# Moving one adaLN chunk, a reciprocal and a fold, and splitting the bias adds, in a two-layer hybrid attention trunk

## What was changed

Chunk 7 of layer 0 leaves its place beside chunk 6 and joins chunks 8 and 9; all three are now consumed by PE ahead of the last quarter of the output projection. ACT does its two logarithms back to back and copies `swq` after them. Three wide bias adds become twelve adds of one head each. PE does `ssd` and chunk 6 ahead of the sw scores. DVE does the epsilon add and reciprocal for `ssd` ahead of the mla softmax, and scales the df outputs before it normalises mla; ACT's square root comes before the mla exponentials. The fold of the norm's scale with the modulation comes before layer 0's first norm.

```diff
--- before.py
+++ after.py
@@ -62,7 +62,7 @@
 
 FIRST_ADA = (0, 2, 1, 3)
 EARLY_ADA = [(4, 5), (10, 11)]
-LATE_ADA = (8, 9)
+LATE_ADA = (7, 8, 9)
 FFN_ADA = [(0, 10), (0, 11)] + [(1, c) for c in range(10)]
 WOUT_ORDER = (1, 2, 3, 0)
 HALVES = 2 * PER_EXPERT
@@ -155,7 +155,7 @@
         ada(l, *EARLY_ADA[l])
         win(l, "sbq", "sbk", "sbv", "swq", "swkv")
         if l == 0:
-            ada(l, 6, 7)
+            ada(l, 6)
         s.extend(("wout", l, i) for i in WOUT_ORDER)
         if l == 0:
             ada(l, *LATE_ADA)
@@ -234,7 +234,7 @@
         w(l, "swkv")
         m(("av", l, "df", 1), ("ssd", l))
         if l == 0:
-            ada(0, 6, 7)
+            ada(0, 6)
         m(("av", l, "sb", 0), ("av", l, "sb", 1))
         m(("av", l, "sw", 0), ("av", l, "sw", 1))
         m(("av", l, "mla", 0), ("av", l, "mla", 1))
@@ -961,14 +961,14 @@
                     act.wait_ge(lg_full if c else lg_half, gcount(l, "sb") if c else hfcount(l, "sb"))
                     then(A(sA[:, half(c)], lg[:, 2 * c:2 * c + 2, :].rearrange("p a b -> p (a b)"), ACT.Abs))
                     then(A(sA[:, half(c)], sA[:, half(c)], ACT.Exp, scale=-1.0))
-                A(sA[:, half(0)], sA[:, half(0)], ACT.Ln, bias=1.0).then_inc(sb_log, 1)
-                copy_proj("swq")
-                A(sA[:, half(1)], sA[:, half(1)], ACT.Ln, bias=1.0).then_inc(sb_log, 1)
+                for c in range(2):
+                    A(sA[:, half(c)], sA[:, half(c)], ACT.Ln, bias=1.0).then_inc(sb_log, 1)
 
                 def weigh(c):
                     act.wait_ge(sb_arg, 2 * l + c + 1)
                     A(sA[:, half(c)], sA[:, half(c)], ACT.Exp).then_inc(ex_full if c else ex_half, 1)
 
+                copy_proj("swq")
                 av(l, "df", 0)
                 turned_heads(l, "df", 1)
                 weigh(0)
@@ -983,15 +983,14 @@
                 A(tmp[:, 1, :], b, ACT.Copy, scale=1.0 / HD).then_inc(misc_free, 1)
                 if l == 0:
                     ada(0, 6)
-                    ada(0, 7)
                 av(l, "sb", 0)
                 av(l, "sb", 1)
                 exps_half(l, "sw", sinks=True)
                 av(l, "sw", 0)
                 av(l, "sw", 1)
-                exps_half(l, "mla")
                 act.wait_ge(dn_inv, l + 1)
                 A(tmp[:, 1, :], tmp[:, 1, :], ACT.Sqrt).then_inc(dn_rs, 1)
+                exps_half(l, "mla")
                 if l:
                     for h in range(EARLY_SPLITS):
                         high(0, h)
@@ -1028,10 +1027,9 @@
                     act.wait_ge(misc_full, full_of[("av", 0, "mla", 1)])
                     for h in range(F_SPLITS):
                         f_high(h)
-                    for c in LATE_ADA[:-1]:
+                    for c in LATE_ADA:
                         ada(0, c)
                     root(0, [0])
-                    ada(0, LATE_ADA[-1])
                     xt(0, 1, tokens_high)
                 else:
                     root(0, [0])
@@ -1334,10 +1332,10 @@
 
             def finish_biases():
                 dve.wait_ge(bias_in, 16 * 2 * H * NT)
-                every = lambda m: m.unsqueeze(1).to_broadcast([P, H, NT * T])
-                V.tensor_tensor(bias_df[:], bias_df[:], every(mask[:]), ALU.add)
-                then(V.tensor_tensor(far, far, mask[:], ALU.add))
-                then(V.tensor_tensor(bias_sw[:], bias_sw[:], every(far), ALU.add))
+                for dst, m in ((bias_df, mask[:]), (bias_sw, mask[:]), (bias_sw, far)):
+                    for h in range(H):
+                        ins = V.tensor_tensor(dst[:, h, :], dst[:, h, :], m, ALU.add)
+                    then(ins)
 
                 then(V.tensor_scalar(bias_sw[:, :, P:T], bias_sw[:, :, P:T], NEG, None, ALU.add))
 
@@ -1494,7 +1492,6 @@
                 negate()
                 meanwhile(6)
                 normalise(l, "df1", 5 * l + 2, neg_lam=nl)
-                meanwhile(7)
 
                 for c in range(2):
                     dve.wait_ge(sb_log, 2 * l + c + 1)
@@ -1524,26 +1521,28 @@
                     softmax_half(l, "sw", c, HD ** -0.5, bias_sw[:, 2 * c:2 * c + 2, :], sinks=True)
                 for c in range(2):
                     normalise_half(l, "sw", c, 5 * l + 4, sinks=True)
+                dve.wait_ge(misc_free, use_of[("ssd", l)] + 1)
+                then(V.tensor_scalar(tmp[:, 1, :], tmp[:, 1, :], RMS_EPS, None, ALU.add))
+                V.reciprocal(tmp[:, 1, :], tmp[:, 1, :]).then_inc(dn_inv, 1)
                 dve.wait_ge(pt_full, hcount(l, "sb", 3))
                 for c in range(2):
                     softmax_half(l, "mla", c, (HD + ROPE) ** -0.5, mask[:].unsqueeze(1).to_broadcast([P, 2, 512]))
-                dve.wait_ge(misc_free, use_of[("ssd", l)] + 1)
-                then(V.tensor_scalar(tmp[:, 1, :], tmp[:, 1, :], RMS_EPS, None, ALU.add))
-                V.reciprocal(tmp[:, 1, :], tmp[:, 1, :]).then_inc(dn_inv, 1)
-                for c in range(2):
-                    normalise_half(l, "mla", c, 5 * l + 5)
                 dve.wait_ge(dn_rs, l + 1)
                 for c in range(2):
                     ins = V.scalar_tensor_tensor(oT(6 + c), oT(6 + c), gdf[:, l:l + 1],
                                                  tmp[:, 1, T * c:T * c + T], ALU.mult, ALU.mult)
                 ins.then_inc(df_out, 1)
+                for c in range(2):
+                    normalise_half(l, "mla", c, 5 * l + 5)
                 for c in LATE_ADA:
                     meanwhile(c)
                 if l:
                     for h in range(EARLY_SPLITS):
                         low(0, h)
 
-                if l:
+                if l == 0:
+                    fold(0, 0, 1, 9)
+                else:
                     fold(2, 1, 1, 9)
                 dve.wait_ge(misc_free, use_of[("av", l, "mla", 1)] + 1)
 
@@ -1556,7 +1555,6 @@
                 y_half = lambda t, i: lg[:, 2 * t + i, :]
                 layer_norm(l, 0, y_half, mixed_done)
                 if l == 0:
-                    fold(0, 0, 1, 9)
                     for t in range(NT):
                         turned(0, 1, t)
                         if t == 0:
@@ -2087,13 +2085,11 @@
                 turn_heads(l, "df", 1)
                 project(l, "swkv", [(True, 0, P), (False, P, P)])
                 values(l, "df", 1, proj["dfv"], lambda h: HD * h)
-                copied(("win", l, "swkv"))
-                scores(l, "sw", proj["swq"], proj["swk"], HD, pair, pair)
                 b = bank(("ssd", l))
                 copied(("av", l, "df", 1))
                 mm(b, cst[:, C_BLK:C_BLK + P], tmp[:, 0, :], start=True, stop=True).then_inc(misc_full, 1)
                 chunk(6)
-                chunk(7)
+                scores(l, "sw", proj["swq"], proj["swk"], HD, pair, pair)
                 for c in range(2):
                     wait_probs(l, "sb", c)
                     apply(l, "sb", c, proj["sbv"], lambda h: HD * h)
@@ -2129,11 +2125,10 @@
                 for c in range(2):
                     wait_probs(l, "mla", c)
                     apply(l, "mla", c, vm, lambda h: HD * h)
-                for c in LATE_ADA[:-1]:
+                for c in LATE_ADA:
                     chunk(c)
                 copied(("av", l, "mla", 1))
                 output(WOUT_ORDER[-1])
-                chunk(LATE_ADA[-1])
                 xt(l, 1)
                 if l == 0:
                     swiglu()
```

## The computation

```python
mod = (cond @ w_ada[layer] + b_ada[layer])[:, None, :]
sh_m, sc_m, g_m, sh_f, sc_f, g_f = jnp.split(mod, 6, axis=-1)
h = x * (1.0 + sc_m) + sh_m
proj = h @ w_in[layer]
o_mla = _mla(...)              # softmax over latent q, k
o_swa = _swa(...)              # window, sinks, relative bias
o_sb = _stick_breaking(...)    # exp(log_sigmoid(z) + reversed cumsum), s < t
o_df = _diff_attention(...)    # two softmax maps, then an RMS norm per head
mix = jnp.concatenate([o_mla, o_swa, o_sb, o_df], -1) @ w_out[layer]
x = _layernorm(ALPHA * x + (1.0 + g_m) * mix, ...)
h = x * (1.0 + sc_f) + sh_f
f = _swiglu(h, ...) if layer == 0 else _moe(h, ...)
x = _layernorm(ALPHA * x + (1.0 + g_f) * f, ...)
```

## The kernel as it stood

| what | value |
|---|---|
| time, median of 3 | 1369.42 us (1366.45 to 1373.24) |
| profiled execution | 1373.24 us, span 1371.4 us |
| PE / DVE / ACT busy | 95% / 82% / 62% |
| chain of waits, by engine | PE 78%, DVE 12%, DMA 3%, ACT 3% |
| mean granted PE clock | 0.984 |
| layer 0's mixing tail, 132 to 158 us | PE 22.1 us of 26, granted clock 0.74 |
| DVE idle before layer 0's first norm | 8.98 us |
| DVE idle before layer 1's first norm | 15.55 us |

### One profiled run, no edit

One profiled execution on the slowest core, in us unless ns is written; L12 is line 12 of the kernel. 1 busy time (PEld: TensorE's weight loads), 2 busy tenths in 40 slices (PEclk: granted clock), 3 DMA queues, 4 the chain that ended last, 5 costly groups with the idle time before them and its releaser, 6 DMA issues.

```text
span 1371.4 us, 18961 instructions
## 1 busy us (share of the span) xinstructions
PE 1302.3 (95%) x6550; PEld 1054.9 (77%) x6551; DVE 1131.0 (82%) x1327; ACT 855.1 (62%) x1223; POOL 56.0 (4%) x81
## 2 busy tenths in 40 slices
PE   5998989999998999899999999999999999999996
PEld 3686549999876874578888888888888888888774
DVE  6779668988963766589988898898898889888996
ACT  2425544444443365477877877878878778778773
POOL 0420010000000000000000000000000000000100
PEclk9999899999999999899999999999999999999998
DMA  9996268998873542389999999999999999999960
GB/s 346 318 369 224 97 221 276 320 321 324 297 264 92 205 134 63 124 305 335 371 384 401 377 378 369 374 375 365 384 363 373 385 360 377 383 363 380 386 265 32
DMA packets 208252, 414.12 MB, mean 302 GB/s; under 512 B 10872, under 2 KB 68632, under 8 KB 208192
## 3 DMA queue, kind: packets, MB, share of 16 engines
q1 hardware_dynamic: 200848, 391.93, 80.0%
q0 software_dynamic: 6336, 20.26, 4.4%
q10 hardware_dynamic: 1008, 1.13, 0.3%
HBM read 407.52 MB, written 7.88 MB: 303 GB/s over the span
## 4 chain that ended last, share of the span: by engine, by line
PE 78%; DVE 12%; DMA 3%; ACT 3%; POOL 2%; issue 1%; SPq 1%; DVEq 0%; ACTq 0%
PE lg L2203 11%; PE lg L2205 11%; PE lg L2204 10%; PE misc L2204 6%; PE misc L2203 6%; PE misc L2205 6%; PE lg L2113 3%; PE misc L1886 3%; PE lg L1974 3%; PE lg L1973 3%; PE lg L1975 3%; DVE w_lo L1347 3%; PE lg L1989 1%; PE lg L1988 1%; PE lg L1990 1%; DMA ring<-in_w_ada 1%
## 5 line engine op out<-in xcount | busy, mean ns | idle before, releaser
L1347 DVE TENSOR_TENSOR w_lo<-ring,w_hi 128x1024 fp32r<-128x1024 f32 x528 | 616.6, 1220 | 60.6 <-ACT w_hi L897 60.2
L897 ACT ACTIVATE w_hi<-ring 128x1024 fp32r<-128x1024 f32 x528 | 526.6, 1060 | 24.9 <-PE lg L2205 13.9
L2203 PE MATMUL lg<-w_hi,h_hi 128*128 128x512 f32 (+1 forms) x768 | 292.3, 381 | 4.6 <-DVE w_lo L1347 4.5
L2205 PE MATMUL lg<-w_hi,h_lo 128*128 128x512 f32 (+1 forms) x768 | 287.6, 374 | 0.0
L2204 PE MATMUL lg<-w_lo,h_hi 128*128 128x512 f32 (+1 forms) x768 | 287.1, 374 | 0.0
L2203 PEld LDWEIGHTS lg<-w_hi,h_hi 128*128 128x128 f32 x768 | 144.7, 188 | 34.2 <-DVE w_lo L1347 4.8
L2205 PEld LDWEIGHTS lg<-w_hi,h_lo 128*128 128x128 f32 x768 | 144.3, 188 | 28.2
L2204 PEld LDWEIGHTS lg<-w_lo,h_hi 128*128 128x128 f32 x768 | 144.4, 188 | 25.8
L2203 PE MATMUL misc<-w_hi,a_hi 128*128 128x512 f32 x352 | 141.6, 402 | 0.0
L2204 PE MATMUL misc<-w_lo,a_hi 128*128 128x512 f32 x352 | 139.5, 396 | 0.0
L2205 PE MATMUL misc<-w_hi,a_lo 128*128 128x512 f32 x352 | 138.7, 394 | 0.0
(11 more groups left out here) (368 smaller groups left out, 1644.9 us busy)
## 6 DMA issues: line engine op xcount, KB each, us to landing
ring<-in_moe_w_gate SPq DMA_DIRECT2D x88, 1024.0 KB, 6.4
ring<-in_moe_w_up SPq DMA_DIRECT2D x88, 1024.0 KB, 6.4
ring<-in_moe_w_down SPq DMA_DIRECT2D x88, 1024.0 KB, 5.4
ring<-in_w_ada SPq DMA_DIRECT2D x48, 1024.0 KB, 8.0
ring<-in_w_in SPq DMA_DIRECT2D x18, 1024.0 KB, 11.0
ring<-in_ffn_w_gate SPq DMA_DIRECT2D x11, 1024.0 KB, 6.5
ring<-in_ffn_w_up SPq DMA_DIRECT2D x11, 1024.0 KB, 6.5
ring<-in_ffn_w_down SPq DMA_DIRECT2D x11, 1024.0 KB, 6.2
```

The source lines that it names most:

```text
L897: A(w_hi[:, h % SPLITS, :], half_slot(ring, h), ACT.Copy).then_inc(hi_ready, 1)
L1347: V.tensor_tensor(half_slot(w_lo, h), half_slot(ring, h), w_hi[:, h % SPLITS, :].bitcast(F32), ALU.subtract).then_inc(lo_ready, 1)
L2203: mm(out_, hi, wh[:, c0:c0 + n], start=first, stop=False)
L2205: ins = mm(out_, lo, wh[:, c0:c0 + n], start=False, stop=last)
```

## A guess before measuring

Bound by one serial chain between PE, DVE and ACT in the mixing sub-layers. Layer 0: -2 + 3.8 + 6.3 - 1.8 = +6.3, about +7 with the clock; layer 1 +5.3; sum +12.3, from 1369.4 to 1382 us, range 1375 to 1388.

## On the chip

New time over old: 1.0176, so slower.

The changed kernel took 1392.62 us (median of 4 executions, 1391.69 to 1393.65) against 1371.33 us for the kernel before in the same comparison: 21.3 us more. Over all of its 13 executions (1390.03 to 1397.35 us) the ratio is 1.0176, 95% interval 1.0153 to 1.0199. The median of these 13 is 1394.1, so a difference to 1392.62 could as well be read some 1.5 us larger. The profiled execution took 1390.03 us, its span is 1388.2 us, 16.8 more than that of the profile before: here the lowest time of the changed kernel's 13 stands beside the highest of the four of the kernel before. The direction was forecast, the size was not: 1382 with a top of 1388.

The account below looks back on a forecast made before the run.

Parts of the forecast that it names:

- the reciprocal: DVE's epsilon add and reciprocal ahead of the mla logits' read: each layer's projection starts 3.8 us later, without slack.
- the clock: PE's low clock: layer 0's sum rises from +6.3 to about +7 us; possibly 3 more before the last projection quarter.
- the new order of the sum of squares and the sw scores: On PE, sw scores behind the sum of squares, which waits for an ACT copy: +1.5 us in layer 1.
- The wait for chunk 9: Layer 0 tail: DVE's sum waits for PE to consume chunk 7; +6.3 us before the last projection, possibly 3 more.
- The head and the sw scores: Layer 0 head: one chunk's matmuls gone, sum of squares first on PE; 1 to 4 us off, likely 2.
- the saving of chunk 7's work: Layer 0 head: eight DVE passes, about 6 us, leave the place before the stick-breaking scans, which end about 1.2 us earlier.
- The twelve narrow bias adds: Layer 0 head, DVE: twelve 128x512 adds at about 0.62 us replace 5.2 us, +2.2 us.
- the earlier fold: Layer 0 tail: the fold ahead of the norm gives back 1.8 us.
- The way in which the kernel might have come out faster: Shorter PE idle before sw scores keeps clock high, chunk 9's wait shorter, reciprocal overlaps in layer 1: near 1366; faster 0.05.

## Afterwards

### Why the prediction had the direction right and the size wrong

The main cause of the measured loss is what stands ahead of the output projection on DVE: the epsilon add and the reciprocal (0.42 + 3.35 us), put between the sw and the mla softmax, in both layers. With these put back, together with the square root and the scaling that hang on them, the changed kernel fell from 1392.6 to 1381.6 us, 11.0 of the 21.3 us lost. Two smaller causes make up the rest. With chunk 7 consumed by PE before the third quarter of the projection it fell by 5.9, with the sw scores ahead of the sum of squares by 5.7, and with all three it took 1369.3 us, the time of the kernel before (ratio 0.9994, 0.9975 to 1.0013). Each difference is uncertain by some 3 us. The steps of the prediction that failed are the clock, which it booked at under 1 us, and the new order of the sum of squares and the sw scores, which it held for a small cost inside a gain.

**The reciprocal: place right, price too low.** The prediction said that the projection overwrites the banks that the mla softmax reads, that there was no slack (the read ended at 157.7 us, the projection started at 157.82), and that each layer's projection starts 3.8 us later. The trace agrees: PE idled 4.27 and 4.28 us there instead of 0.61 and 0.60. But it priced the delay alone, 7.6 us for both layers. Behind the 4.3 us of idle PE also stood at the low clock, so the projections took 22.53 and 23.31 us instead of 20.84, another 4.2 us.

**The wait for chunk 9: right, a little short.** It said that DVE's sum of chunk 9 must wait until PE has consumed chunk 7 from the same accumulator, that PE would do so only after mla, and that this puts 6.3 us, perhaps 3 more for the clock, before the last quarter. DVE waited 12.38 us, PE 5.35, and with chunk 9's slow matmuls the stretch from the start of the late chunks to the last quarter grew from 0.91 to 8.99 us, so by 8.1. The last quarter took 9.08 us instead of 7.11. With chunk 7 consumed earlier 5.9 us came back, less than the trace's 10, in part because PE then idled longer (2.98 us instead of 1.56) before the transposes behind the projection.

**The head and the sw scores: the sign was wrong in sum.** The prediction expected the head of layer 0, up to the sb values, to end 2 us earlier, 1 to 4, and the new order of sum of squares and sw scores to cost 1.5 us in layer 1: together half a microsecond saved. In the two traces the head of layer 0 got 1.4 us shorter (59.8 to 58.4), though with the same order other runs show 57.6 to 61.3, and that of layer 1 got 2.4 us longer without the kernel before's stretch of low clock. The prediction booked the saving of chunk 7's work and the cost of the new order as one small gain. Measured apart, the order cost 5.7 us over both layers: PE waited 2.60 us for a copy that ACT does behind an exponential, and in layer 0 the scores then took 3.09 us at the low clock instead of 1.68. What chunk 7's departure saved had been there to gain: with the scores ahead again and chunk 7 still gone the head of layer 0 took 54.8 us, 5.0 less than in the kernel before.

**The clock: the term that was missing.** The sum held less than 1 us for it, with a remark of 3 more. Filling PE's idle times before the projections and before chunk 9 with useless matmuls that fit into them, all waits left as they are, brought 7.7 us back (1384.9), the projections to 20.87 us and the last quarter to 7.11. So some 8 of the 21.3 us or more are clock, since the slow sw scores of layer 0 stayed, and at most some 13.6 are waits and work. The prediction's 12.3 us comes near that second part, partly by luck, since its terms for the head and the fold were off. The Trainium skill, on the page "TensorE: Matmul & The Clock Gate", section "What's actually happening", says that a hardware block sets the gate "based on how busy the PE has been recently"; the trace agrees, with 0.88 and 0.76 of full clock in the 14 us around the idle of 4.3 us, and 1.00 in the same stretches of the kernel before, where PE idled 0.6 us.

**Small terms.** The twelve narrow bias adds took 7.6 us instead of 5.2, 2.4 where 2.2 was said. The copy of `swq` behind the second logarithm made PE wait 1.88 us instead of 0.94 and 0.93 before it projects `swkv`; the prediction had not booked this 1 us in layer 1. The norm of layer 0 did get shorter: from the start of DVE's first sum to the first SwiGLU matmul 17.2 us instead of 19.6, where the prediction had 1.8 us for the earlier fold. But the fold's three operations had held DVE for only 0.66 us there, and no row gives it 1.8; chunk 9's matmuls and copies left the same stretch, and the transposes ran at the high clock (1.09 us instead of 1.97). What each of these gave was not separated. The way in which the kernel might have come out faster did not happen in layer 0: PE idled less before the sum of squares and the sw scores (2.60 us instead of 4.52), but the scores ran at the low clock all the same.

Open: the router's matmuls, which score the experts in layer 1, took 3.72 us before and with the filler, but 5.0 to 5.9 in the changed kernel and in every trace without filler, even with all three moves undone (5.42). What sets the clock there was not separated, and neither was how the 7.7 us split between the three places. It is open, too, why 2.60 us of idle before the sum of squares were followed by the low clock in layer 0 (sw scores 3.09 us) and not in layer 1 (1.69 us).

### What to carry to other kernels

Before an operation is moved ahead on an engine that has idle time, look at what that engine frees next: here 3.8 us of work in front of a PSUM read held back a projection that had no slack. Expect a new idle time of PE like the 4.3 and 5.4 us here to cost twice, once as the wait and once as the slower matmuls behind it; 2.6 us did so in one layer here and not in the other. Where the wait can't be removed, filler matmuls that fit into it can bring the second part back (7.7 us here), and ones that don't fit cost it again (the time rose to 1394.0). Before an operation is put first in PE's order, look at which copy it waits for: the scores behind it wait too (5.7 us here). When a sum is deferred and shares two accumulators with its neighbours, its consumer has to be moved along, or the sum after next waits for it.

### What the runs showed of the hardware

After 4.3 us without matmuls in the changed kernel PE came back at its low level in both layers (granted clock 0.57 and 0.50 in the first 4 us of the projections), and it did not where 3.70 us of that time were filled (1.00 in both layers). At the low level a 128x512 matmul of the projection took up to 1201 ns against 592. Executions of one kernel differ by this too: the kernel before ran at mean granted clocks of 0.981 to 0.988, and took 1374.2 us at 0.981 and 1366.9 at 0.988. A 128x512 reciprocal on DVE took 3.35 us where an add of the same shape took 0.68. Four adds of 128x512 took 2.50 us where one of 128x2048 took 2.29.
